# A PEER expert stage on one core: the tokens of each product divided as 512 and 64 in place of 288 and 288

### Which function is being tuned?

```python
def peer_ffn(x, wq, subkeys, u, v):
    ...
    gate = jax.nn.softmax(s_top, axis=-1)
    ...
    def expert_block(args):
        xs, es, gs = args
        h = jax.nn.gelu(jnp.einsum('td,thkd->thk', xs, u[es], preferred_element_type=jnp.float32), approximate=False)
        return jnp.einsum('thk,thkd->td', gs * h, v[es].astype(jnp.float32)).astype(x.dtype)
```

### Which lines change?

The constant PARTS divides the tokens at 512, so the first of the two parts of each product has the 512 prompt tokens and fills its bank, and the second has the 64 sample tokens. This holds for the first product, the second one, and the second one of the last groups (late_product). The two parts now lie one behind the other over the bank boundary, so the GELU and the add read 576 consecutive values in place of two runs of 288. TP_ is 512 and T is 576.

```diff
--- before.py
+++ after.py
@@ -2174,6 +2174,7 @@
 
 
     NR = NG - EARLY
+    PARTS = (slice(0, TP_), slice(TP_, T))
     with ExitStack() as ctx:
         def sb(name, shape, dt=F32):
             return ctx.enter_context(sbuf(nc, name, shape, dt))
@@ -2191,6 +2192,10 @@
         banks = (op[:, 0], op[:, 1], hp[:, 0], hp[:, 1])
         names = ["u_in0", "u_in1", "v_in0", "v_in1", "g_in0", "g_in1", "kept", "uh", "ul", "vh", "vl", "h_made",
                  "gelud", "gated", "ah", "al", "out_made", "added", "zeroed", "early_in0", "early_in1"]
+        def joined(x):
+
+            return x.rearrange("p a t -> p (a t)")[:, 0:T]
+
         with stage(nc, *names) as (block, s):
             u_in, v_in, g_in = (s.u_in0, s.u_in1), (s.v_in0, s.v_in1), (s.g_in0, s.g_in1)
             early_in = (s.early_in0, s.early_in1)
@@ -2247,10 +2252,10 @@
                         if not first:
                             pe.wait_ge(s.gelud, g * EG + (e - 1))
                         for half in range(2):
-                            t = slice(half * HALF, (half + 1) * HALF)
+                            t = PARTS[half]
                             c = slice(e * P, (e + 1) * P)
                             for k in range(KD):
-                                ins = three_passes(nc, hp[:, e, half, 0:HALF], u_hi[j][:, k, c], u_lo[j][:, k, c],
+                                ins = three_passes(nc, hp[:, e, half, 0:t.stop - t.start], u_hi[j][:, k, c], u_lo[j][:, k, c],
                                                    m.x_hi[:, k, t], m.x_lo[:, k, t], k == 0, k == KD - 1)
                         ins.then_inc(s.h_made, 1)
 
@@ -2261,10 +2266,10 @@
                         if not (first and n < 2):
                             pe.wait_ge(s.added, g * KD + (n - 1))
                         for half in range(2):
-                            t = slice(half * HALF, (half + 1) * HALF)
+                            t = PARTS[half]
                             c = slice(n * P, (n + 1) * P)
                             for e in range(EG):
-                                ins = three_passes(nc, op[:, n % 2, half, 0:HALF], v_hi[:, j, e, c], v_lo[:, j, e, c],
+                                ins = three_passes(nc, op[:, n % 2, half, 0:t.stop - t.start], v_hi[:, j, e, c], v_lo[:, j, e, c],
                                                    a_hi[:, j, e, t], a_lo[:, j, e, t], e == 0, e == EG - 1)
                         ins.then_inc(s.out_made, 1)
 
@@ -2286,10 +2291,10 @@
                         if not (first and n in (2, 3)):
                             pe.wait_ge(s.added, g * KD + (n - (1 if first and n < 2 else 3)))
                         for half in range(2):
-                            t = slice(half * HALF, (half + 1) * HALF)
+                            t = PARTS[half]
                             c = slice(n * P, (n + 1) * P)
                             for e in range(EG):
-                                ins = three_passes(nc, banks[n % 4][:, half, 0:HALF], v_hi[:, j, e, c], v_lo[:, j, e, c],
+                                ins = three_passes(nc, banks[n % 4][:, half, 0:t.stop - t.start], v_hi[:, j, e, c], v_lo[:, j, e, c],
                                                    a_hi[:, j, e, t], a_lo[:, j, e, t], e == 0, e == EG - 1)
                         ins.then_inc(s.out_made, 1)
 
@@ -2325,8 +2330,7 @@
                         act.wait_ge(s.h_made, g * EG + (e + 1))
                         if not (first and j == 0):
                             act.wait_ge(s.al, g * EG + (e - 1))
-                        nc.scalar.activation(a_raw[:, e, :].rearrange("p (a t) -> p a t", a=2),
-                                             hp[:, e, :, 0:HALF], ACT.Gelu).then_inc(s.gelud, 1)
+                        nc.scalar.activation(a_raw[:, e, :], joined(hp[:, e]), ACT.Gelu).then_inc(s.gelud, 1)
                         high(g, j, e)
 
                 act.sem_inc(s.u_in0, 16)
@@ -2360,9 +2364,9 @@
                 def add(g, ns, late=False):
                     for n in ns:
                         dve.wait_ge(s.out_made, g * KD + (n + 1))
-                        a = acc[:, n, :].rearrange("p (a t) -> p a t", a=2)
+                        a = acc[:, n, :]
                         o = banks[n % 4] if late else banks[n % 2]
-                        nc.vector.tensor_tensor(a, a, o[:, :, 0:HALF], ALU.add).then_inc(s.added, 1)
+                        nc.vector.tensor_tensor(a, a, joined(o), ALU.add).then_inc(s.added, 1)
 
                 def gate(j, e, h):
                     nc.vector.tensor_tensor(a_raw[:, e, :].rearrange("p (u t) -> p u t", u=NU),
```

### Where does the old version spend its time?

How to read it: one execution, slowest core, us unless ns; L and a number is a source line. 1 busy time by engine, 2 the same in 40 slices (tenths; PEclk the granted TensorE clock), 3 DMA queues, 4 the chain that set the end, 5 groups by cost and what they waited for, 6 DMA issues and landing times. The chain is left out here.

```text
span 5467.6 us, 98570 instructions
## 1 busy us (share of the span) xinstructions
PE 4854.5 (89%) x38586; PEld 4588.0 (84%) x38586; DVE 3224.9 (59%) x6587; ACT 1681.4 (31%) x2610; POOL 353.5 (6%) x190
## 2 busy tenths in 40 slices
PE   5877789699999999999877677887999999999998
PEld 5736478699999999999876364887999999999998
DVE  2464569785555555557634645697845555555577
ACT  2322132683222222222122221327832222222222
POOL 0200035000000000000002000450000000000000
PEclk9888699899999999999988786998999999999999
DMA  2330022466233233234323300214653323323253
GB/s 82 108 150 1 38 83 73 121 198 210 113 119 129 113 127 121 113 124 173 122 69 101 146 1 38 83 72 140 200 189 121 127 113 129 119 113 135 102 190 119
DMA packets 389329, 631.62 MB, mean 116 GB/s; under 512 B 27616, under 2 KB 326112, under 8 KB 347296
## 3 DMA queue, kind: packets, MB, share of 16 engines
q1 hardware_dynamic: 387136, 621.13, 32.3%
q10 hardware_dynamic: 2016, 8.26, 0.4%
HBM read 526.91 MB, written 152.36 MB: 124 GB/s over the span
## 5 line engine op out<-in xcount | busy, mean ns | idle before, releaser
L235 PE MATMUL ex_op<-ex_ah,ex_vl 128*128 128x288 f32 x3584 | 1063.0, 297 | 7.6 <-DVE ex_acc L2365 6.4
L237 PE MATMUL ex_op<-ex_ah,ex_vh 128*128 128x288 f32 x3584 | 1058.5, 295 | 0.0
L236 PE MATMUL ex_op<-ex_al,ex_vh 128*128 128x288 f32 x3584 | 1057.6, 295 | 0.0
L2365 DVE TENSOR_TENSOR ex_acc<-ex_acc,ex_op 128x576 f32<-128x576 f32 x896 | 673.0, 754 | 548.5 <-PE ex_op L237 541.5
L235 PE MATMUL ex_hp<-x_hi,ex_ul 128*128 128x288 f32 x3072 | 907.0, 295 | 15.7 <-PEq L122 15.7
L237 PE MATMUL ex_hp<-x_hi,ex_uh 128*128 128x288 f32 x3072 | 907.7, 295 | 0.0
L236 PE MATMUL ex_hp<-x_lo,ex_uh 128*128 128x288 f32 x3072 | 906.8, 295 | 0.0
L235 PEld LDWEIGHTS ex_op<-ex_ah,ex_vl 128*128 128x128 f32 x3584 | 673.8, 188 | 15.1 <-DVE ex_acc L2365 15.1
L237 PEld LDWEIGHTS ex_op<-ex_ah,ex_vh 128*128 128x128 f32 x3584 | 673.9, 188 | 0.0
L236 PEld LDWEIGHTS ex_op<-ex_al,ex_vh 128*128 128x128 f32 x3584 | 673.8, 188 | 0.0
L2314 ACT ACTIVATE ex_vh<-ex_v 128x2048 fp32r<-128x2048 f32 x128 | 245.6, 1919 | 1140.1 <-PE ex_op L237 860.3
(11 more groups left out here) (415 smaller groups left out, 9048.0 us busy)
## 6 DMA issues: line engine op xcount, KB each, us to landing
ex_u<-in_peer_uT SPq DMA_DIRECT2D x128, 1024.0 KB, 7.6
ex_v<-in_peer_v SPq DMA_DIRECT2D x128, 1024.0 KB, 6.8
gate_matrix<-g_stage SPq DMA_DIRECT2D x18, 4096.0 KB, 15.9
ex_g<-gate_matrix SPq DMA_DIRECT2D x128, 576.0 KB, 5.0
dec_k<-in_cache_kT SPq DMA_DIRECT2D x16, 1536.0 KB, 10.3
dec_v<-in_cache_v SPq DMA_DIRECT2D x16, 1536.0 KB, 7.6
out_s_k<-in_cache_k_kept SPq DMA_DIRECT2D x128, 190.5 KB, 6.2
out_s_v<-in_cache_v_kept SPq DMA_DIRECT2D x128, 190.5 KB, 6.2
```

The costliest lines, as they stand in the source:

```text
L235: nc.tensor.matmul(out, w_lo, x_hi, start=first, stop=False)
L236: nc.tensor.matmul(out, w_hi, x_lo, start=False, stop=False)
L237: return nc.tensor.matmul(out, w_hi, x_hi, start=False, stop=last)
L2365: nc.vector.tensor_tensor(a, a, o[:, :, 0:HALF], ALU.add).then_inc(s.added, 1)
```

### How fast was the old version?

| | before |
|---|---|
| time, median of 2 runs | 5467.69 us |
| profiled execution, its own time | 5469.36 us |
| span of the profile | 5467.6 us |
| mean granted TensorE clock | 0.933 of full speed |
| PE busy (matmul) | 4854.5 us, 89% |
| PEld busy (weight load) | 4588.0 us, 84% |
| DVE busy | 3224.9 us, 59% |
| ACT busy | 1681.4 us, 31% |

### What was predicted before the run?

The prediction took TensorE to bound the expert stages: 226 + 120 - 2 x 133 = 80 ns more per pair, times 10752 = 860 us, so 5468 + 860 = 6328 us, given as 6310 us, range 6120 to 6490.

### Did it help?

New time over old: 1.1491, so slower.

| | before | after |
|---|---|---|
| time, median of 2 runs | 5467.69 us | 6285.16 us (6282.33 to 6288.0) |
| ratio after / before | | 1.1491, 95% interval 1.1463 to 1.1518 |
| profiled execution, its own time | 5469.36 us | 6288.0 us |
| span of the profile | 5467.6 us | 6286.2 us |
| mean granted TensorE clock | 0.933 | 0.94 |

The change costs 817.5 us, which is 76.0 ns for each of the 10752 pairs of one wide and one narrow matmul.

The account below looks back on a forecast made before the run.

Parts of the forecast that it names:

- TensorE alone sets the pace: Expert stages: matmuls in flight all 700 us at full clock, one every 132.95 ns, so all added time lands on the end.
- a matmul costs its columns or its load, whichever is longer: Expert matmuls: columns plus about 13 ns where the load is hidden; 64-column matmuls in a row cannot hide theirs, 120 ns.
- The length of a load: Weight loads: 188 ns shown for 128 columns, 135 ns for 64, so about 107 ns of streaming for 128 columns.
- 107 + 13 = 120 ns: Cost of each 64-column expert matmul: 107 ns of weight streaming plus the 13 ns beside the columns.
- the 226 ns that were put in from the output projection: Cost of each 512-column expert matmul, from three output projection matmuls in 0.68 us at full clock.
- The sum itself: Expert stages: 80 ns more per pair, times 10752 = 860 us, on top of 5468 us; 6328 us, stated as 6310.
- The strongest way to the other side: Expert stages: loads queue ahead, narrow matmul 39 ns, pair stays 266 ns, time 5470 us; within 2% given 0.04.
- The adds and GELUs cost nothing more: Adds and GELUs of the expert stages: they read the same 576 elements, so no change in time was counted.
- The fear of a lower clock from thinner work: TensorE clock: a granted clock lowered by thinner work would cost more than forecast; no size or chance of its own.

### Why was the prediction right?

Main cause: after the change half of the expert matmuls move only 64 columns, and each of them is charged a load of 128 columns of weights, because only one load runs ahead of the matmul in progress. Such loads start about 111 ns apart in a row, whether the matmul has 64 columns or 128. Before, every 288-column matmul took 133 ns and hid its load; now a wide one takes about 230 ns and a narrow one 111 ns. That is 340.5 ns a pair against 265.9 ns, over 10752 pairs, on an engine that had nothing else to wait for. 5467.69 us became 6285.16 us.

- That TensorE alone sets the pace was right. Both expert stages grew by 818 us in sum, the whole loss, and matmuls filled 700 us of 700 after the change, at the full clock (2.4 GHz), as before it.
- That a matmul costs its columns or its load, whichever is longer, was right. With parts of 448 and 128 tokens the kernel took 6021.44 us, and the 128-column matmuls started 0.11 us apart just like those of 64 columns, though at twice the columns slow streaming would have taken twice as long. With parts of 320 and 256, both longer than a load, it took 5485.31 us, 0.26% above the kernel before. With only half the columns of weights loaded for the 64-token part it took 5776.65 us and the loads started 57.5 ns apart.
- The length of a load was read before the result from two rows of loads: 188 ns for 128 columns, 135 ns for 64, so 0.83 ns per column and about 107 ns for 128. The steps between starts, 111 ns for 128 columns and 57.5 ns for 64, give (111 - 57.5) / 64 = 0.84 ns per column. The Trainium skill, page "TensorE: Matmul & The Clock Gate", section "LDWEIGHTS (loading the stationary operand)", gives the time in ns as the columns over 1.2. By that an estimate for 128 columns is 107 ns; the 111 ns between starts here lie 4% above it.
- Taking 107 + 13 = 120 ns for the narrow matmul was the small error: the 13 ns that a matmul costs beside its columns do not come on top of a load. It takes 111 ns, 9 ns less. Against that, the wide matmul took about 230 to 232 ns, 4 to 6 ns more than the 226 ns that were put in from the output projection (three in 0.68 us, which is nearer 227). The two errors partly cancel, and that is luck: 75 to 76 ns more a pair were measured where 80 were forecast. The sum itself came to 6328 us, 43 us above the 6285.16 us measured; it was given as 6310 us without a reason, which cut the miss to 25 us.
- The strongest way to the other side was that loads queue ahead so well that a narrow matmul costs 39 ns. With wide and narrow matmuls by turns, where a wide one had room for two loads, the kernel took 6290.39 us, within 0.1% of the time with them in rows, and only one load ran ahead.
- The adds and GELUs cost nothing more, as assumed: the add kept its 754 ns and only waited longer, 970.7 us in sum against 548.5 us, and the GELU took 654 ns against 651 ns.
- The fear of a lower clock from thinner work did not come true: 1.00 was granted in the expert stage, though half of its matmuls were narrow.

### What carries over to other kernels?

When a row of tokens must be divided over two banks, weigh each part against the load of its stationary block and not only against the bank: where the smaller part still outlasts a load, the division costs about the same (288/288 and 320/256 within 0.3% here; 256 columns took 120 ns, a load 111 ns), and below that each matmul of the smaller part is charged the whole load (128 columns and 64 columns both 111 ns). Widths between 128 and 256 columns were not run. Measure the load's price from the steps between starts of loads, or, if no row shows them back to back, from the durations of loads of two widths. Putting wide and narrow matmuls by turns did not win the loss back (6290.39 us against 6285.16 us).

### What did the runs show of the hardware that was not expected?

- A matmul's cost beside its columns (at one column per cycle of the full 2.4 GHz clock) is not one constant: 13 ns with 288 columns (133 ns), 14 ns with 320 (147 ns), 13 ns with 256 (120 ns), but about 20 ns with 448 columns (207 ns between starts). With 512 columns it differs inside one row of 24 wide matmuls after a narrow row (starts in us, kernel with 512 and 64):

```profile
4994.01 0.40 PE L236 MATMUL ex_hp<-x_lo,ex_uh 128*128 128x512 f32 x1
...
4994.94 0.39 PE L237 MATMUL ex_hp<-x_hi,ex_uh 128*128 128x512 f32 x1
...
4999.02 0.39 PE L237 MATMUL ex_hp<-x_hi,ex_uh 128*128 128x512 f32 x1
```

  The four steps after the first matmul, which had still waited for its load, take 0.93 us, 232 ns each, the eighteen behind them 4.08 us, 227 ns each, which is the pace of the output projection (three in 0.68 us). Where only 6 wide ones stand in a row, they stay near 232 ns. No run here tells why, nor why 448 columns never came down from 207 ns.
- The load runs one ahead of the matmul and not two, seen when wide and narrow matmuls alternate: after the two loads of a pair (0.30 us) nothing is loaded for the rest of the 0.34 us. The Trainium skill, page "TensorE: Matmul & The Clock Gate", section "The mechanism", says in its list of what overlaps that loads overlap running matmuls only where the row groups differ; the paragraph ahead of that list also allows a load into a background weight buffer. The traces here disagree with the list and fit the paragraph: all blocks are 128 x 128, and loads that take 111 ns back to back were hidden under 288-column matmuls at 133 ns each. In series the two would have taken more than 200 ns.
